# Moving small fp32 products of TensorE and adding identity products in a two-layer recurrent/attention/MoE kernel

## The chip, the core and the metric

The kernel runs on one core of one Trainium2 chip. The metric is the device time of one execution in microseconds (us), as the median of three runs. The profile is of one further execution.

## What is computed

A trunk of two layers over 256 tokens of width 1024, all in fp32. Layer 0 is a recurrent block (`rg_lru`) with a dense feed-forward part, layer 1 an attention with three branches and an MoE feed-forward part with 8 experts, two per token. After each feed-forward part comes an embedding gate. The parts that the change touches:

```python
# compressed branch of the attention: 15 blocks of keys, 16 heads of 64
dist_c = pos[:, None] - (cmp_start + CMP_BLOCK - 1)[None, :]
bias_c = tbl[rel_bucket(dist_c)].transpose(2, 3, 0, 1)
s_c = jnp.einsum('bsgrd,bcgd->bgrsc', q, k_cmp) + bias_c
p_c = masked_softmax(s_c, dist_c >= 0)
...
# routing of the MoE part
logits = (x @ w_router).astype(jnp.float32)
top_val, top_idx = lax.top_k(logits, TOP_K)
...
for e in range(N_EXPERTS):
    y = y + combine[..., e:e + 1] * swiglu(x, w_gu[e], w_down[e])
```

## The kernel before, in words

Every engine has its own instruction list, written out by hand; semaphores tie them together, and nothing is reordered by a scheduler. The weights come in chunks of 128x2048 fp32 (1 MB). A chunk goes through three steps: SyncE loads it into one of 7 buffers (`raw`), ScalarE rounds it to `whi` (`hi_to`, line 594), VectorE subtracts to get the rest `wlo` (`lo_to`, line 988). `whi` and `wlo` have 3 buffers each. TensorE then makes each product of three (`mm3` and its kin, lines 1579 to 1581 and 1608 to 1610): high by high, high by low, low by high. Chunks are counted along the whole program: `C_IN` and `C_OUT` for the recurrent block, `C_FFN`, `C_PG0` for the gate, `C_KV` and `C_W1` for the keys and values, `C_Q` for the queries (4 chunks), `C_WO` for the output of the attention (4 chunks), `C_RT` for the router, `C_MOE` for the experts. A chunk may be started on TensorE when `lo_done` has reached its number.

Small products stand between them, in plain fp32; TensorE runs each such product as two instructions (the profile counts 46 for the 23 bias products). Those of this change are

- the bias products (line 1787): 23 products of 33 rows by 16 columns, whose sums VectorE copies to `cbias` (line 1226);
- the compressed scores (line 1892): 32 products, 16 heads for each half of the tokens (`b` 0 and 1), 15 columns each. VectorE takes them in `compressed_logits` (lines 1289 to 1292);
- `keep_warm(bank, n)` (line 1590): n products of the 128x128 identity by itself, whose result nobody reads.

The attention loop runs over `n` = 0 to 31, one head of one half of the tokens each. In iteration n TensorE makes the scores of n+2 (line 1927), the transposes of n-1 (line 1940) and the weighted sums of n-3 (line 1953). VectorE adds the bias and takes the minimum (line 1357), ScalarE takes the exponent (line 875), VectorE or ScalarE copies the transposed probabilities (`PTs`). The compressed branch is interleaved: logits at n = 1, 2, masks at n = 3, 4, sums on TensorE at n = 5, 9, taken over by VectorE in `compressed_out` at n = 6, 10 (line 1310). The chunk `C_WO + 2` is rounded and subtracted in halves in this loop (`half_hi` at n = 10, 12, `half_lo` at n = 15, 16, line 998).

The recurrent block ends with VectorE's order `scan_of(0)`, `lo_to(9)`, `y_of(0)`, `inputs_of(1)`, `y_lo(0)`, `scan_of(1)`, `lo_to(10)`, `y_of(1)`, `y_lo(1)`, `lo_to(11)`. `yl_done` counts the two halves of y; TensorE waits for the first before chunk `C_OUT` and for the second before chunk `C_OUT + 2`.

Ahead of the experts stands the routing: logits, `sel` (line 1427), counts on TensorE (lines 2008 to 2012), positions and the matrix `Pm` on VectorE (lines 1439 to 1445), then `gather` (line 2020), whose result VectorE and ScalarE split into `xeh` and `xel` (line 1451), then the first expert product.

## Time and profile before

| | |
|---|---|
| median of three runs | 1585.06 us (1581.69, 1585.06, 1586.55) |
| the profiled execution's own time | 1585.86 us, its span 1584.0 us |
| mean granted TensorE clock, as a share of full speed | 0.982 |
| TensorE busy (matmuls) | 1537.5 us, 97% |
| VectorE, ScalarE busy | 1242.8 us (78%), 1029.9 us (65%) |
| DMA | 448.23 MB, mean 283 GB/s |

Times inside the execution are counted from the start of the span. TensorE's busy time is of pipelined instructions and says nothing about how full its array is; what matters are the stretches in which it issues nothing, the granted clock in a stretch, and how many instructions fit in it. The experts take the time from 549.5 us on; all that the change touches lies ahead of that.

### The profile page before, as it was taken

The numbers are of one execution on the slowest core, as the hardware profiler recorded it, in microseconds if no ns is written. First come the engines' busy times: TensorE is split into PE (matmuls) and PEld (weight loads), VectorE is DVE, ScalarE is ACT, GpSimd is POOL, SyncE is SP. The second block draws the span as 40 slices with busy tenths as digits, with TensorE's granted clock in tenths as the row PEclk, the third lists the DMA queues.
The fourth block names the chain that finished last, engine by engine and source line by source line (L and its number), as shares of the span: only waits on it lengthen the run. The fifth ranks groups of instructions, "written<-read, shape, count | busy, mean of one in ns | idle before, by whom it ended". The sixth has DMA issues, their size and how long they took to land.

```text
span 1584.0 us, 21582 instructions
## 1 busy us (share of the span) xinstructions
PE 1537.5 (97%) x8051; PEld 1301.1 (82%) x8051; DVE 1242.8 (78%) x1127; ACT 1029.9 (65%) x971; POOL 27.9 (2%) x39
## 2 busy tenths in 40 slices
PE   7899999999989799999999999999999999999997
PEld 7889999889978688888888888888888888888886
DVE  6864544567676688898898898898898899889886
ACT  5744444365465477777777777776776777777774
POOL 1000000010000100000000000000000000000000
PEclk9999999989889899999999999999999999999999
DMA  9559855455401489999999999999999999999970
GB/s 303 201 128 219 297 186 186 160 179 202 134 28 41 153 310 372 355 353 372 359 346 373 367 340 368 367 346 363 367 352 351 376 346 350 379 348 350 379 286 27
DMA packets 209374, 448.23 MB, mean 283 GB/s; under 512 B 9307, under 2 KB 53691, under 8 KB 209324
## 3 DMA queue, kind: packets, MB, share of 16 engines
q1 hardware_dynamic: 204780, 431.41, 76.7%
q0 software_dynamic: 4112, 15.34, 4.2%
q10 hardware_dynamic: 432, 0.79, 0.2%
q8 instruction: 35, 0.57, 0.2%
q14 instruction: 15, 0.12, 0.0%
HBM read 442.26 MB, written 5.24 MB: 283 GB/s over the span
## 4 chain that ended last, share of the span: by engine, by line
PE 89%; DVE 6%; ACT 2%; issue 1%; DMA 1%; SPq 1%; DVEq 0%; ACTq 0%
PE ps L1579 23%; PE ps L1581 23%; PE ps L1580 23%; PE ps L1608 4%; PE ps L1610 4%; PE ps L1609 4%; PE ps L2069 2%; DVE wlo L988 1%; DMA raw<-in_rg_w_in_dram 1%; PE ps L1953 1%; PE ps L1892 1%; PE ps L1597 1%; ACT whi L594 1%; PE ps L2042 1%; PE ps L2041 1%
## 5 line engine op out<-in xcount | busy, mean ns | idle before, releaser
L988 DVE TENSOR_TENSOR wlo<-raw,whi 128x2048 fp32r<-128x2048 f32 x409 | 931.9, 2281 | 241.4 <-ACT whi L594 239.1
L594 ACT ACTIVATE whi<-raw 128x2048 fp32r<-128x2048 f32 x409 | 780.0, 1909 | 359.9 <-PE ps L1581 258.0
L1579 PE MATMUL ps<-whi,xeh 128*128 128x512 f32 x896 | 359.1, 401 | 2.4 <-DVE xel L1451 2.4
L1581 PE MATMUL ps<-whi,xel 128*128 128x512 f32 x896 | 354.3, 395 | 0.0
L1580 PE MATMUL ps<-wlo,xeh 128*128 128x512 f32 x896 | 353.9, 395 | 0.0
L1581 PEld LDWEIGHTS ps<-whi,xel 128*128 128x128 f32 x896 | 168.5, 188 | 40.8
L1579 PEld LDWEIGHTS ps<-whi,xeh 128*128 128x128 f32 x896 | 168.4, 188 | 40.4 <-issue 2.6
L1580 PEld LDWEIGHTS ps<-wlo,xeh 128*128 128x128 f32 x896 | 168.6, 188 | 38.0
L1579 PE MATMUL ps<-whi,hth 128*128 128x512 f32 x448 | 178.5, 398 | 0.0
L1608 PE MATMUL ps<-xTh,whi 128*128 128x256 f32 x608 | 174.5, 287 | 3.3 <-ACT xrp L683 1.6
L1581 PE MATMUL ps<-whi,htl 128*128 128x512 f32 x448 | 177.2, 395 | 0.0
L1580 PE MATMUL ps<-wlo,hth 128*128 128x512 f32 x448 | 177.0, 395 | 0.0
L1610 PE MATMUL ps<-xTh,wlo 128*128 128x256 f32 x608 | 172.9, 284 | 0.0
L1609 PE MATMUL ps<-xTl,whi 128*128 128x256 f32 x608 | 172.9, 284 | 0.0
L1608 PEld LDWEIGHTS ps<-xTh,whi 128*128 128x128 f32 x608 | 117.6, 193 | 5.1 <-issue 4.4
L1609 PEld LDWEIGHTS ps<-xTl,whi 128*128 128x128 f32 x608 | 117.6, 193 | 0.5
L1610 PEld LDWEIGHTS ps<-xTh,wlo 128*128 128x128 f32 x608 | 117.5, 193 | 0.0
L1581 PEld LDWEIGHTS ps<-whi,htl 128*128 128x128 f32 x448 | 84.2, 188 | 20.4
L1579 PEld LDWEIGHTS ps<-whi,hth 128*128 128x128 f32 x448 | 84.2, 188 | 19.6
L1580 PEld LDWEIGHTS ps<-wlo,hth 128*128 128x128 f32 x448 | 84.2, 188 | 19.6
L1579 PE MATMUL ps<-whi,xTh 128*128 128x512 f32 (+1 forms) x128 | 47.5, 371 | 5.7 <-DVE xTl L1121 4.0
L1580 PE MATMUL ps<-wlo,xTh 128*128 128x512 f32 (+1 forms) x128 | 47.1, 368 | 0.0
(303 smaller groups left out, 1494.2 us busy)
## 6 DMA issues: line engine op xcount, KB each, us to landing
raw<-in_moe_w_gu_dram SPq DMA_DIRECT2D x224, 1024.0 KB, 5.1
raw<-in_moe_w_down_dram SPq DMA_DIRECT2D x112, 1024.0 KB, 5.1
raw<-in_ffn_w_gu_dram SPq DMA_DIRECT2D x24, 1024.0 KB, 6.4
raw<-in_ffn_w_down_dram SPq DMA_DIRECT2D x12, 1024.0 KB, 5.0
raw<-in_rg_w_in_dram SPq DMA_DIRECT2D x8, 1024.0 KB, 13.1
raw<-in_ple_w_gate_dram SPq DMA_DIRECT2D x8, 1024.0 KB, 5.0
raw<-in_rg_w_out_dram SPq DMA_DIRECT2D x4, 1024.0 KB, 13.2
raw<-in_nsa_w_q_dram SPq DMA_DIRECT2D x4, 1024.0 KB, 5.4
```

The source lines that it names most:

```text
L594: nc.scalar.activation(whi[:, n % SPL, 0:width], raw[:, n % RAW, 0:width], ACT.Copy)\
L988: v.tensor_tensor(wlo[:, n % SPL, 0:width], raw[:, n % RAW, 0:width], whi[:, n % SPL, 0:width].bitcast(F32), ALU.subtract).then_inc(lo_don ...
L1579: mm(to, sh, mh_, start=start, stop=False)
L1580: mm(to, sh, ml_, start=False, stop=False)
L1581: return mm(to, sl, mh_, start=False, stop=stop)
L1597: last = nc.tensor.transpose(ps[:, bank(t, h), P * k:P * k + P], xn[:, t, o:o + P], ident)
L1608: mm(to, wh[:, k, cs], xTh[:, k, :], start=a, stop=False)
L1609: mm(to, wh[:, k, cs], xTl[:, k, :], start=False, stop=False)
L1610: last = mm(to, wl[:, k, cs], xTh[:, k, :], start=False, stop=z)
L1892: last = mm(ps[:, 5 + 2 * b, NC * h:NC * h + NC], qs[h % 2][:, h // 2, P * b:P * b + P].bitcast(F32), kcd[:, NC * g:NC * g + NC], start=Tr ...
L1953: last = mm(ps[:, 4 + 2 * br + b, DH * (h % 8):DH * (h % 8) + DH], PTs[:, n % 2, o:o + P], vn[:, br, P * k + DH * (h // 8):P * k + DH * (h ...
L2069: last = nc.tensor.transpose(ps[:, 4, P * f:P * f + P], hm[:, j % 2, P * f:P * f + P], ident)
```

## The change

It has five parts.

1. The bias products go to two places. Blocks 0 to 8 stand ahead of the first product with `w_out`, each followed by one identity product; blocks 9 to 22 stay behind the gate products, with an identity product after every second. VectorE copies the two parts to `cbias` in `take_bias` (called twice), the first time between `y_lo(0)` and `inputs_of(1)`; and `y_of(0)` moves ahead of `lo_to(9)`, `y_lo(0)` ahead of `inputs_of(1)`.
2. Behind the second part of the bias products, two runs of 8 identity products stand among the transposes of `N_KV`.
3. The compressed scores are made by pairs of heads: 16 products between query chunks `C_Q + 2` and `C_Q + 3`, 8 after `C_Q + 3`, 8 after the first two scores of the loop. Their banks are now 2 and 3, so the first two transposes of the loop wait until VectorE has read them (`sc_done`).
4. Chunk `C_WO + 1` is no longer rounded and subtracted among the queries (`min(m // 2 + 3, 5)`) but in halves in the loop at the places of `C_WO + 2`, whose halves go to n = 18, 20 on ScalarE and n = 23, 24 on VectorE.
5. Identity products in the routing: 36 ahead of the wait for `sel`, 10 ahead of the wait for `Pm`, 12 behind `gather`.

```diff
@@ ScalarE
-                hi_to(C_Q + m // 2 + 3)
+                hi_to(C_Q + min(m // 2 + 3, 5))
...
-                if n in (10, 12):
-                    half_hi(C_WO + 2, n // 2 - 5)
+                if n in (10, 12, 18, 20):
+                    half_hi(C_WO + 1 + n // 17, 0 if n in (10, 18) else 1)
@@ VectorE
+            def take_bias(k, j0, j1):
+
+                dve.wait_ge(cb_ps, k)
+                for b in range(TB):
+                    first = 8 * (1 - b)
+                    c0, c1 = max(j0 - first, 0), min(j1 - first, NC)
+                    o = H * (first + c0)
+                    last = v.tensor_copy(cbias[:, b, :, c0:c1],
+                                         ps[:, 3, o:o + (c1 - c0) * H].rearrange("p (c h) -> p h c", h=H))
+                    if b and k == 1:
+                        last.then_inc(setup_ev, 1)
+                    else:
+                        link(last)
...
+            y_of(0)
             lo_to(9)
-            y_of(0)
+            y_lo(0)
+            take_bias(1, 0, 9)
             inputs_of(1)
-            y_lo(0)
             scan_of(1)
...
-                if n in (15, 16):
-                    half_lo(C_WO + 2, n - 15)
+                if n in (15, 16, 23, 24):
+                    half_lo(C_WO + n // 8 - (n + 1) % 2, (n + 1) % 2)
@@ TensorE
+            def compressed_bias(blocks, bank, every):
+
+                for j in blocks:
+                    at_ = 353 - CS * j
+                    last = mm(ps[:, bank, H * j:H * j + H], hotv[:, 1, at_:at_ + P], relb[:, :], start=True, stop=True)
+                    if j % every == 0:
+                        keep_warm(0, 1)
+                last.then_inc(cb_ps, 1)
...
+            compressed_bias(range(9), 3, 1)
+            pe.wait_ge(yl_done, 1)
+            w = arrive(C_OUT, 2)
+            rows_part(w, 0, low_banks, xTh, xTl, 0, True)
+            pe.wait_ge(setup_ev, 1)
+            rows_part(w, 0, low_banks, xTh, xTl, 1, True).then_inc(pe_used, 1)
...
-            compressed_bias(range(23)).then_inc(setup_ps, 1)
-            for t, h in quarters:
-                norm_T(N_KV, t, h)
+            compressed_bias(range(9, 23), 3, 2)
+            norm_T(N_KV, 0, 0)
+            norm_T(N_KV, 0, 1)
+            keep_warm(1, 8)
+            norm_T(N_KV, 1, 0)
+            norm_T(N_KV, 1, 1)
+            keep_warm(1, 8)
...
+            def compressed_scores(pairs):
+
+                for hp in pairs:
+                    pe.wait_ge(ql_done, 2 * hp + 2)
+                    for b in range(TB):
+                        for par in range(2):
+                            h = 2 * hp + par
+                            g = h // 8
+                            last = mm(ps[:, 2 + b, NC * h:NC * h + NC], qs[par][:, hp, P * b:P * b + P].bitcast(F32),
+                                      kcd[:, NC * g:NC * g + NC], start=True, stop=True)
+                        if hp == KD - 1:
+                            last.then_inc(sc_ps, 1)
...
+                if n == 2:
+                    pe.wait_ge(kcd_done, 1)
+                    pe.wait_ge(gt_done, 1)
+                    compressed_scores((0, 1, 2, 3))
+                if n == 3:
+                    compressed_scores((4, 5))
...
-                if n == 1:
-                    pe.wait_ge(gt_done, 1)
+                if n < 2:
+                    pe.wait_ge(sc_done, n + 1)
...
-            compressed_scores(0)
+            compressed_scores((6, 7))
...
             p_T(2, 2)
+            keep_warm(3, 36)
...
+            keep_warm(3, 10)
             pe.wait_ge(p_ready, 1)
             gather(0)
             gather(1, 6)
+            keep_warm(3, 12)
             pe.wait_ge(pTl_done, 2)
```

Three places of the order. VectorE at the end of the recurrent block; L1149 is `y_of`, L1136 `inputs_of`, L1121 `y_lo`, L1141 the scan, L1158 the copies of `take_bias`:

```order
 L1141 SCALAR_TENSOR_TENSOR r_<-a_,i_ 128x256 x4
-L988 TENSOR_TENSOR wlo<-raw,whi 128x2048
 L1149 TENSOR_TENSOR gg<-gg,r_ 128x1024
+L988 TENSOR_TENSOR wlo<-raw,whi 128x2048
+L1121 TENSOR_TENSOR xTl<-gg,xTh 128x1024
+L1158 COPY cbias<-ps 128x16
+L1158 COPY cbias<-ps 128x16x9
 L1136 SCALAR_TENSOR_TENSOR xrp<-xn,xrp 128x4x256
-L1121 TENSOR_TENSOR xTl<-gg,xTh 128x1024
 L1141 SCALAR_TENSOR_TENSOR xrp<-xn,xrp 128x256 x4
```

The first y product and its low half have moved ahead of `inputs_of(1)`, and two copies have come in between.

TensorE at the head of the attention loop before; L1610 is the last query product, L1927 and L1928 are scores, L1892 the compressed scores, L1940 transposes:

```order
L1610 MATMUL ps<-xTh,wlo 128x256
L1927 MATMUL ps<-kdh,q 128x256
L1928 MATMUL ps<-kdl,q 128x256
L1927 MATMUL ps<-kdh,q 128x256
L1928 MATMUL ps<-kdl,q 128x256
L1892 MATMUL ps<-kcd,q 128x15 x16
L1927 MATMUL ps<-kdh,q 128x256
L1928 MATMUL ps<-kdl,q 128x256
L1892 MATMUL ps<-kcd,q 128x15 x16
L1927 MATMUL ps<-kdh,q 128x256
```

The same place of the changed kernel, where L1622 is the last query product, L1897 the compressed scores, L1958 and L1959 the scores:

```order
L1622 MATMUL ps<-xTh,wlo 128x256
L1897 MATMUL ps<-kcd,q 128x15 x8
L1958 MATMUL ps<-kdh,q 128x256
L1959 MATMUL ps<-kdl,q 128x256
L1958 MATMUL ps<-kdh,q 128x256
L1959 MATMUL ps<-kdl,q 128x256
L1897 MATMUL ps<-kcd,q 128x15 x8
L1958 MATMUL ps<-kdh,q 128x256
```

Half of the compressed scores are left here; the other 16 products stand 48 query products earlier.

TensorE in the routing of the changed kernel; L1786 are transposes of the embedding, L1602 identity products, L2038 to L2042 the counts, L2050 `gather`:

```order
L1786 MATMUL ps<-sq,pn 128x128 x4
L1602 MATMUL ps<-sq 128x128 x36
L2038 MATMUL ps<-sel,sq 128x8
L2039 MATMUL ps<-sel,ones 128x8
L2040 MATMUL ps<-sel,sq 128x8
L2041 MATMUL ps<-sel,ones 128x8
L2042 MATMUL ps<-sel,ones 128x8
L1602 MATMUL ps<-sq 128x128 x10
L2050 MATMUL ps<-Pm,xn 128x128 x16
L1602 MATMUL ps<-sq 128x128 x12
L2082 TENSOR_LOAD metai
```

The three rows of identity products are new; the rest stands in the order that it had.

## Rows read from the trace of the kernel before

**Rows 1.** The page: TensorE's granted clock in 40 slices, tenths of full speed.

```profile
PEclk9999999989889899999999999999999999999999
```

**Rows 2.** TensorE's waits, whole span: us in total, times, longest us.

```profile
PE ps L1927 <- DVE nmx L1357: 6.2, 11, 0.8
...
PE ps L1892 <- DVE q L1268: 1.2, 1, 1.2
...
PE ps L1787 <- ACT psg L782: 0.8, 1, 0.8
```

**Rows 3.** Stretches: length, busy time (instructions) of each engine, granted clock, DMA.

```profile
73.90:80.80 6.90, 5.10 (x12) 4.07 (x13) 6.81 (x8) 3.26 (x6) 0.00 (x0) 0.51 0.40 137
343.40:347.00 3.60, 2.88 (x26) 2.88 (x26) 3.23 (x8) 3.50 (x8) 1.39 (x2) 1.00 0.00 0
347.00:360.70 13.70, 13.05 (x61) 12.64 (x61) 8.93 (x14) 6.28 (x8) 2.77 (x5) 0.50 0.73 240
421.40:425.50 4.10, 2.90 (x26) 2.90 (x27) 2.01 (x11) 1.98 (x9) 0.00 (x0) 1.00 0.77 256
425.50:446.00 20.50, 20.00 (x87) 18.79 (x86) 9.12 (x41) 5.58 (x23) 0.00 (x0) 0.50 0.01 1
...
534.70:545.00 10.30, 5.58 (x25) 5.48 (x26) 8.14 (x29) 2.50 (x3) 0.00 (x0) 0.50 0.49 190
```

**Rows 4.** Stretches of line 1892 alone; then identity products from 521.3 to 526.8.

```profile
422.60:425.50 2.90, 2.90 (x26) 2.90 (x27) 1.00 0.89 330
427.40:434.00 6.60, 6.60 (x32) 6.60 (x32) 0.50 0.00 1
...
L1590 PE MATMUL ps<-sq 128*128 128x128 f32 x48 | 5.5, 275 | 0.0
```

**Rows 5.** Timeline, end of the recurrent block: start, us, engine, line [idle before, releaser].

```profile
73.10 1.22 DVE L1136 SCALAR_TENSOR_TENSOR xrp<-xn,xrp 128x1024 f32<-128x1024 f32 x1
74.37 1.23 DVE L1121 TENSOR_TENSOR xTl<-gg,xTh 128x1024 fp32r<-128x1024 f32 x1
75.52 2.43 DVE L1141 TENSOR_TENSOR_SCAN xrp<-xn,xrp 128x256 f32<-128x256 f32 x4
75.70 0.77 PE L1579 MATMUL ps<-whi,xTh 128*128 128x512 f32 x1 [4.02 <-DVE xTl L1121]
...
82.54 1.23 DVE L1121 TENSOR_TENSOR xTl<-gg,xTh 128x1024 fp32r<-128x1024 f32 x1 [1.13 <-ACT xTh L733]
83.68 2.29 DVE L988 TENSOR_TENSOR wlo<-raw,whi 128x2048 fp32r<-128x2048 f32 x1
...
89.05 0.39 PE L1579 MATMUL ps<-whi,xTh 128*128 128x512 f32 x1
```

**Rows 6.** Timeline: the first product with `w_kv`.

```profile
355.78 0.55 PE L1608 MATMUL ps<-xTh,whi 128*128 128x256 f32 x1 [0.65 <-DVE xTl L1047]
```

**Rows 7.** Timeline of VectorE in the attention loop.

```profile
427.01 0.41 DVE L1289 TENSOR_TENSOR sc<-ps,cbias 128x240 f32<-128x240 f32 x1 [3.50 <-PE ps L1892]
...
446.36 1.29 DVE L1310 TENSOR_TENSOR xn<-ps,cf 128x512 f32<-128x512 f32 x2 [2.83 <-PE ps L1911]
...
466.52 1.22 DVE L998 TENSOR_TENSOR wlo<-raw,whi 128x1024 fp32r<-128x1024 f32 x1
```

**Rows 8.** Timeline of the routing, up to the first expert product.

```profile
538.14 0.59 PE L2008 MATMUL ps<-sel,sq 128*128 128x8 f32 x2 [4.31 <-DVE sel L1427]
...
540.56 0.17 DVE L1439 SCALAR_TENSOR_TENSOR rt<-ps,sel 128x16 f32<-128x16 f32 x1 [1.44 <-PE ps L2012]
...
541.19 0.48 DVE L1445 TENSOR_SCALAR Pm<-sq,posit 128x128 fp32r<-128x128 f32 x2
...
541.73 5.38 PE L2020 MATMUL ps<-Pm,xn 128*128 128x128 f32 x32 [1.28 <-DVE Pm L1445]
...
548.00 0.68 DVE L1451 TENSOR_TENSOR xel<-ps,xeh 128x512 fp32r<-128x512 f32 x1
549.54 0.49 PE L1579 MATMUL ps<-whi,xeh 128*128 128x512 f32 x1 [2.44 <-DVE xel L1451]
```

More of the change, by code:

```diff
@@ L995, in half_lo @@
                 else:
-                    dve.wait_ge(hi_half, 1)
+                    dve.wait_ge(hi_half, n - C_WO)
                 cs = slice(CH // 2 * part, CH // 2 * (part + 1))
@@ L1222, in _ @@
                 xT_lo(N_KV, t, h)
-            dve.wait_ge(setup_ps, 3)
-            for b in range(TB):
-                o = 8 * H * (1 - b)
-                link(v.tensor_copy(cbias[:, b, :, :], ps[:, 3, o:o + NC * H].rearrange("p (c h) -> p h c", c=NC)))
+            take_bias(2, 9, 23)
             v.tensor_scalar(cmask[:, :, :], cbias[:, :, 0, :], NEG / 10, None, ALU.is_gt).then_inc(setup_ev, 1)
@@ L1263, in _ @@
             for m in range(KD):
-                lo_to(C_Q + m // 2 + 3)
+                lo_to(C_Q + min(m // 2 + 3, 5))
                 for par in range(2):
@@ L1288, in compressed_logits @@
                 dve.wait_ge(sc_ps, b + 1)
-                link(v.tensor_tensor(sc[:, b, :, :], ps[:, 5 + 2 * b, 0:H * NC].rearrange("p (h c) -> p h c", c=NC),
+                link(v.tensor_tensor(sc[:, b, :, :], ps[:, 2 + b, 0:H * NC].rearrange("p (h c) -> p h c", c=NC),
                                      cbias[:, b, :, :], ALU.add))
@@ L1715, in _ @@
                 in_block(blk)
-            pe.wait_ge(gelu_done, 4)
-            pe.wait_ge(yl_done, 1)
-            for n in range(2):
-                rows_product(C_OUT + n, 2 * n, low_banks, xTh, xTl, n == 0).then_inc(pe_used, 1)
-            pe.wait_ge(yl_done, 2)
-            rows_pair(C_OUT + 2, 4, low_banks, xTh, xTl, between=N_FFN0)
+            def compressed_bias(blocks, bank, every):
[5 more added lines that the diff above has]
+                last.then_inc(cb_ps, 1)
+            pe.wait_ge(gelu_done, 4)
             pe.wait_ge(relb_in, 16)
@@ L1725, in _ @@
             pe.wait_ge(hot_in, 16)
+            compressed_bias(range(9), 3, 1)
[4 more added lines that the diff above has]
+            rows_part(w, 0, low_banks, xTh, xTl, 1, True).then_inc(pe_used, 1)
+            rows_product(C_OUT + 1, 2, low_banks, xTh, xTl, False).then_inc(pe_used, 1)
+            pe.wait_ge(yl_done, 2)
+            rows_pair(C_OUT + 2, 4, low_banks, xTh, xTl, between=N_FFN0)
             pe.wait_ge(x_upd, 1)
@@ L1781, in _ @@
             rows_pair(C_PG0 + 2, 4, low_banks, xTh, xTl)
-            def compressed_bias(blocks):
-                for j in blocks:
-                    at_ = 353 - CS * j
-                    last = mm(ps[:, 3, H * j:H * j + H], hotv[:, 1, at_:at_ + P], relb[:, :], start=True, stop=True)
-                return last
-            pe.wait_ge(psg_done, 4)
-            compressed_bias(range(23)).then_inc(setup_ps, 1)
-            for t, h in quarters:
-                norm_T(N_KV, t, h)
+            pe.wait_ge(psg_done, 4)
+            compressed_bias(range(9, 23), 3, 2)
[5 more added lines that the diff above has]
+            keep_warm(1, 8)
             def narrow_product(n, to, ready=None):
@@ L1821, in _ @@
             transposed_product(C_KV + 1, 0, ps[:, 2, 0:S])
-            pe.wait_ge(setup_ev, 1)
+            pe.wait_ge(setup_ev, 2)
             value_rows(C_KV + 1, 3).then_inc(pe_used, 1)
@@ L1885, in _ @@
                     compressed()
-            def compressed_scores(b):
-                if b == 0:
-                    pe.wait_ge(ql_done, 2 * KD)
-                for h in range(H):
-                    g = h // 8
-                    last = mm(ps[:, 5 + 2 * b, NC * h:NC * h + NC], qs[h % 2][:, h // 2, P * b:P * b + P].bitcast(F32),
-                              kcd[:, NC * g:NC * g + NC], start=True, stop=True)
-                last.then_inc(sc_ps, 1)
+                if n == 2:
[4 more added lines that the diff above has]
+                    compressed_scores((4, 5))
             def compressed_probs(b):
                 pe.wait_ge(ec_done, b + 1)
-                pe.wait_ge(sc_done, TB)
                 if b:
@@ L1971, in _ @@
                     scores(n + 2)
-                if n == 0:
-                    compressed_scores(1)
                 if n:
@@ L1989, in _ @@
             weighted(NA - 1)
-            pe.wait_ge(lo_half, 1)
+            pe.wait_ge(lo_half, 2)
             rows_product(C_WO, 0, low_banks, q0, q1, True, ready=(oT_done, 2)).then_inc(pe_used, 1)
```

## Prediction

> **What bounds the kernel now.** I read four views in this order. First the page's row of TensorE's clock [rows 1]: it is at full speed (2.4 GHz) in nearly all of the span, and the slices in which it is not lie ahead of the experts. From 549.5 us on the experts run at full clock and TensorE issues without a wait that the view of waits shows, so the change can only move the time at which they start. Second, stretch by stretch, where the clock is at its lower level (1.2 GHz) [rows 3]: 6.9 us behind the recurrent block, 13.7 us at the key/value products, 20.5 us at the head of the attention loop, 10.3 us in the routing. Third, what stands ahead of each fall. Twice it is small products without a gap: 26 bias instructions up to 347.0 and 26 compressed scores up to 425.5 [rows 3]. Twice it is a wait, 4.02 us for the low half of y [rows 5] and 4.31 us for `sel` [rows 8]. Fourth the waits [rows 2]: 1.2 us for the last query, 0.8 us for the gate, and in the loop 6.2 us in 11 waits for VectorE's line 1357, so there VectorE sets part of the pace.
>
> Two paces are needed. A compressed score at full clock takes 2.90/26 = 0.112 us per instruction and at half clock 6.6/32 = 0.206; an identity instruction 5.5/48 = 0.114 [rows 4]. Each product is two instructions. So a product of 15 columns costs TensorE what one of 128 costs. The skill's page "TensorE: Matmul & The Clock Gate" (Back-to-back issue gap) gives a floor of about 25 ns between narrow matmuls; by it the 64 score instructions would need an estimated 1.6 us and not 7.2, and the change would have little to save there. The trace disagrees: 0.112 us, near the 107 ns that the same page (LDWEIGHTS) gives for loading 128 columns.
>
> **The change part by part** (minus is a gain, against the profiled execution's 1585.86 us).
>
> *End of the recurrent block.* TensorE is idle from 75.70 - 4.02 = 71.7 on [rows 5]. Now 9 bias and 9 identity products stand there, 36 instructions x 0.113 = 4.1 us, so it is free at 75.75, as late as before, although `yl_done` comes 1.27 us earlier (`inputs_of(1)`, 73.10 to 74.37, leaves its place). The gain can only be the clock: 5.1 us of the 6.9 us at half clock hold products [rows 3, 5], worth 2.5 us. But VectorE now waits for the bias sums until about 75.8 and copies them (estimate 0.5 us, by the two `Pm` operations of 0.48 us in [rows 8]), then `inputs_of(1)` starts at 76.3 instead of 73.10. From there to `y_lo(1)` it was 82.54 - 73.10 = 9.44 us, of which `y_lo(0)` takes 75.52 - 74.37 = 1.15 with it: 76.3 + 8.3 = 84.6, its chunk split is done 1.1 + 2.3 us later, at 88.0. The third chunk's products began at 89.05 [rows 5]. Bounds 0 and -2.5; I take -1.0, what VectorE's chain leaves. If the clock falls here all the same, it is +0.1.
>
> *Key/value products.* The bias products began at 344.1 [rows 3]. Now 28 + 14 instructions x 0.113 = 4.7 us, 16 transposes of 128 columns at the identity's pace 1.8 us, and 32 identity instructions 3.65 us: 354.3, at full clock. The first product was at 355.78 [rows 6], so -1.5; the rounding and splitting of the third quarter lie under the last 8 identity products. With the clock kept, the products from 355.78 to 360.7 run at full speed: 4.9 us at half, -2.4. Together -3.9. No row shows whether small products with an identity product after every second one hold the clock. If it falls once more for the shortest time seen, 6.9 us, that costs half of it, 3.4, and leaves -0.5. Those are the bounds; I take -3.9, since a third of these instructions and all of the 5.4 us behind them are full products, and before there was none until 351.
>
> *Queries and compressed scores.* From 421.4 to 434.0 TensorE had 1.2 us of wait, 64 score instructions (partly at half clock) and one pair of loop scores [rows 2 to 4]. Without the wait and at full clock it is 7.2 + 0.2 us instead of 12.6: -5.2. The wait goes because neither ScalarE nor VectorE has the chunk `C_WO + 1` between the last queries; all other waits of the moved products are long met. But what was hidden comes out: the first logits (three operations of 0.41 us with their gaps, 1.3 us [rows 7]) used to lie beside the second half of the scores, and are now on VectorE's path, on which scores, masks and copies of the first iterations stand. TensorE's compressed sums, for which VectorE idled 2.83 us before `compressed_out` at 446.36 [rows 7], are as slow as the clock: I expect a fall here as before, since 7 us of small products and waits stand with few full products. So -5.2 + 1.3 = -3.9. The moved halves of `C_WO + 2` add 2 x 1.22 us to VectorE's list at n = 23, 24 [rows 7]; bounds 0 and +2.4, I take +1.4, as the loop goes at VectorE's pace in only part of its iterations. ScalarE's halves have room. Sum -2.5.
>
> Against it stands the new place. 32 score instructions without a break, 3.6 us, now lie among dense query products. Falls came after 26 of them [rows 3]. One short fall costs half of what it covers of chunk `C_Q + 3`; between 0 and 6.9/2 = 3.4 us, I take +2.0.
>
> *Routing.* 36 identity products are 72 x 0.114 = 8.2 us, and the wait they fill is 4.31 us [rows 4, 8]. They start at 533.8 and end at 541.9, so the counts start 3.8 us later than at 538.14. What is given back: the 10 count instructions at full clock, 10 x (0.206 - 0.112) = 0.9, so line 1439 moves from 540.56 by +2.8. From there VectorE's list is the path: it has work without a pause from `Pm` at 541.19 to `xel` at 548.00, so a faster `gather` buys nothing. The 10 identity products (2.3 us from 543.0) end at 545.3, 0.8 us behind `Pm`, and the last 12 end at 551.6, ahead of the 549.54 + 2.8 = 552.3 of the first expert product. Bounds +2.8 and, if the register load waits for the last identity product and 2.44 us follow as before, 554.0 or +4.5. I take +2.8.
>
> *Loads.* Buffers of `C_WO + 1` and `C_WO + 2` come free later, in the loop at about 467 and 479. The chunks that follow into them are for the experts at 549.5; 70 us cover the 1 MB each. Nothing.
>
> Sum: -1.0 - 3.9 - 2.5 + 2.0 + 2.8 = -2.6, so 1583.3 us against the profiled 1585.86. The median of the runs is 0.8 us below that execution, so the forecast is 1582.5 us: no change that can be told (0.3%, or 4.8 us, is about what a measurement of this kernel can tell).
>
> **Rivals.**
>
> *The clock holds, through the queries and perhaps the loop.* Then +2.0 goes, and with sums and small products at full clock another -2.0: -6.6, or 1578.5 us (1580.5 if only the queries hold). For it: in the loop from 446.0 on the clock held with waits in it [rows 1, 2]. Against: every gap-free run of small products in the trace ended in a fall [rows 3]. The skill's page on the clock gate (What's actually happening) says that activity of the PE array releases the throttle; if the moved products counted as such it would hold, and by this trace they don't. Chance 0.25.
>
> *It falls behind the gate products all the same:* -2.6 + 3.4 = +0.8, 1585.9 us. For it: two thirds of the 42 instructions are still small. Chance 0.20.
>
> *It falls in the queries and stays low into the loop, slower than before.* The place is the 16 products between chunks `C_Q + 2` and `C_Q + 3`. Behind them come 5.6 us of products and then again small ones and waits; the fall of 20.5 us [rows 3] is of that kind. From about 418 to 434 at half clock 16 us lose 8: -4.6 + 8.0 = +3.4, 1588.5 us. It decides from 9.2 us of half clock on. Chance 0.10.
>
> *The identity products of the routing add up* to +4.5 instead of +2.8: -0.9, 1584.2 us. Chance 0.08.
>
> The forecast itself has 0.37, with a range of its own from 1580.5 to 1584.5. The range for 8 in 10 is 1577.5 to 1588. Faster by over 0.3% (below 1580.3) takes most of the first rival and a little of the forecast: 0.27. Slower by over 0.3% is the tail of the third: 0.07. Within: 0.66.
>
> **What would show it.** The first chunk with `w_out` starts near 75.8 at full clock and the third near 88.0. The first key/value product starts about 2.5 us earlier than before (1.0 of it inherited) with no half clock behind it. Line 1892's successor has 32, 16 and 16 instructions at 0.112 us, no wait for the last query, and `compressed_out` about 7 us earlier than 446.36. The counts start about 8 us behind the transposes of the embedding, with no wait for `sel`; from line 1427 to the first expert product it takes 2.8 us longer than 549.54 - 538.1. I am wrong if the identity products run faster than 0.114 us, if the clock's falls lie elsewhere, or if VectorE's chain at the end of the recurrent block is not what holds the third chunk.

## The result: 1593.5 us, slower by 0.5%

The changed kernel takes 1593.46 us (median of 5 runs, 1591.47 to 1593.81); the kernel before, run beside it, 1585.72 us (1581.69 to 1586.55). The ratio is 1.0051 with a 95% interval of 1.0036 to 1.0065. The profiled execution took 1593.51 us, its span is 1591.7 us against 1584.0. The forecast was 1582.5 us, with 1577.5 to 1588 us as its range for 8 in 10.

First the stages. Four landmarks of TensorE are enough: the first transposes of the norm behind the recurrent block, those of the norm of layer 1's attention, those of the norm ahead of the experts, and the first expert product. In the kernel before (start, us, then the instruction; its first expert product is in [rows 8]):

```profile
97.60 0.66 PE L1597 MATMUL ps<-sq,xn 128*128 128x128 f32 x4 [0.24 <-DVE xn L1041]
...
385.70 1.91 PE L1597 MATMUL ps<-sq,xn 128*128 128x128 f32 x16
...
517.66 0.66 PE L1597 MATMUL ps<-sq,xn 128*128 128x128 f32 x4 [0.20 <-DVE xn L1041]
```

and in the changed kernel, with the first product of keys and values (L1620) and of the experts (L1591) among them:

```profile
101.42 0.66 PE L1609 MATMUL ps<-sq,xn 128*128 128x128 f32 x4 [0.23 <-DVE xn L1041]
...
364.67 0.36 PE L1620 MATMUL ps<-xTh,whi 128*128 128x256 f32 x1
...
392.45 1.91 PE L1609 MATMUL ps<-sq,xn 128*128 128x128 f32 x16
...
522.78 0.66 PE L1609 MATMUL ps<-sq,xn 128*128 128x128 f32 x4 [0.20 <-DVE xn L1041]
...
557.16 0.49 PE L1591 MATMUL ps<-whi,xeh 128*128 128x512 f32 x1 [0.56 <-issue]
```

| stage, by its last landmark | before | after | difference | forecast |
|---|---|---|---|---|
| recurrent block (to 97.60 / 101.42) | 97.6 | 101.4 | +3.8 | -1.0 |
| gate, keys and values (to 385.70 / 392.45) | 288.1 | 291.0 | +2.9 | -3.9 |
| queries and attention (to 517.66 / 522.78) | 132.0 | 130.3 | -1.6 | -2.5 + 2.0 |
| routing (to 549.54 / 557.16) | 31.9 | 34.4 | +2.5 | +2.8 |
| sum | | | +7.6 | -2.6 |

The two later stages came out near what was forecast. All of the miss lies in the two stages that hold the bias products: together they are 11.6 us above their forecast, the later two 1.4 us below. This is TensorE at the end of the recurrent block (L1733 are the bias products, L1602 the identity products, L1591 the first product with `w_out`):

```profile
72.28 0.39 PE L1733 MATMUL ps<-relb,hotv 33*128 33x16 f32 x2
72.60 0.49 PE L1602 MATMUL ps<-sq 128*128 128x128 f32 x2
73.02 0.39 PE L1733 MATMUL ps<-relb,hotv 33*128 33x16 f32 x2
...
77.46 0.57 PE L1733 MATMUL ps<-relb,hotv 33*128 33x16 f32 x2
...
79.67 0.77 PE L1591 MATMUL ps<-whi,xTh 128*128 128x512 f32 x1
```

The starts tell it. From 73.02 to 77.46 there are six rounds of four instructions, 0.74 us each, where the forecast has 4 x 0.113 = 0.45. The 36 instructions end at 79.67 and not at 72.28 + 4.1 = 76.4. The clock is at its upper level in these six rounds; it falls behind them, within the last two. VectorE in the same stretch:

```profile
74.02 1.22 DVE L1121 TENSOR_TENSOR xTl<-gg,xTh 128x1024 fp32r<-128x1024 f32 x1
79.33 0.53 DVE L1158 COPY cbias<-ps 128x16 f32<-128x16 f32 x2 [4.09 <-PE ps L1733]
79.77 1.22 DVE L1136 SCALAR_TENSOR_TENSOR xrp<-xn,xrp 128x1024 f32<-128x1024 f32 x1
...
88.05 1.23 DVE L1121 TENSOR_TENSOR xTl<-gg,xTh 128x1024 fp32r<-128x1024 f32 x1 [1.13 <-ACT xTh L733]
```

The low half of y is ready at 75.25, so TensorE's products with `w_out` now wait for nothing but the small products ahead of them. VectorE stands idle for 4.09 us for the last bias sum, and the second low half starts at 88.05 where it was at 82.54 [rows 5].

The stretches of the changed kernel (length, busy time and instructions of PE, PEld, DVE, ACT, POOL, granted clock, DMA): both bias blocks, the two falls at them, the two falls at the queries, and the routing.

```profile
72.28:79.67 7.39, 7.39 (x38) 6.05 (x37) 3.27 (x4) 4.04 (x7) 0.00 (x0) 0.86 0.44 142
77.50:84.40 6.90, 6.90 (x20) 5.63 (x20) 4.97 (x8) 0.00 (x0) 0.00 (x0) 0.51 0.15 54
348.24:358.30 10.06, 10.06 (x43) 8.68 (x44) 4.69 (x11) 3.08 (x8) 4.16 (x6) 0.62 0.62 193
350.60:360.80 10.20, 10.20 (x41) 9.12 (x41) 3.48 (x8) 2.00 (x5) 3.29 (x5) 0.50 0.86 274
425.70:429.10 3.40, 3.40 (x18) 3.40 (x18) 0.00 (x0) 0.00 (x0) 0.00 (x0) 0.50 0.00 0
435.90:449.60 13.70, 12.98 (x52) 11.41 (x52) 9.12 (x41) 6.91 (x29) 0.00 (x0) 0.50 0.00 1
538.70:546.80 8.10, 8.10 (x75) 8.10 (x74) 4.99 (x19) 2.50 (x3) 0.00 (x0) 1.00 0.72 261
```

The second bias block ends where the transposes behind it start:

```profile
358.09 1.91 PE L1609 MATMUL ps<-sq,xn 128*128 128x128 f32 x8
```

So its 42 instructions take 9.9 us (4.7 were forecast), in a stretch with a mean clock of 0.62 of full. At both blocks the clock fell all the same, although TensorE had no wait in them: 6.9 and 10.2 us at the lower level, where it was 6.9 and 13.7 [rows 3]. Only in the routing did it hold.

### The profile page after: what moved, and what is told of

Same layout as the page of the kernel before. It is cut to its first block, busy times and chain, and to the rows that moved or that the text cites. A ratio compares the mean times of both kernels' runs of the same rounds, so it can differ in the third digit from the quotient of the medians.

```text
span 1591.7 us, 21946 instructions
## 1 busy us (share of the span) xinstructions
PE 1556.1 (98%) x8231; PEld 1317.6 (83%) x8231; DVE 1242.6 (78%) x1130; ACT 1029.6 (65%) x972; POOL 27.9 (2%) x39
## 4 chain that ended last, share of the span: by engine, by line
PE 90%; DVE 4%; DMA 3%; ACT 2%; issue 1%; SPq 1%; DVEq 0%; ACTq 0%
PE ps L1591 23%; PE ps L1593 23%; PE ps L1592 23%; PE ps L1620 4%; PE ps L1622 3%; PE ps L1621 3%; DMA raw<-in_ffn_w_gu_dram 2%; PE ps L1602 2%; PE ps L2101 2%; DMA raw<-in_rg_w_in_dram 1%; DVE wlo L988 1%; PE ps L1984 1%; ACT whi L594 1%; PE ps L1609 1%; PE ps L1733 1%
## 5 line engine op out<-in xcount | busy, mean ns | idle before, releaser
L1591 PE MATMUL ps<-whi,xeh 128*128 128x512 f32 x896 | 359.1, 401 | 0.6 <-issue 0.6
L1593 PE MATMUL ps<-whi,xel 128*128 128x512 f32 x896 | 354.3, 395 | 0.0
L1591 PEld LDWEIGHTS ps<-whi,xeh 128*128 128x128 f32 x896 | 168.4, 188 | 38.5 <-issue 0.7
L1591 PE MATMUL ps<-whi,hth 128*128 128x512 f32 x448 | 178.5, 398 | 0.0
L1620 PE MATMUL ps<-xTh,whi 128*128 128x256 f32 x608 | 174.2, 287 | 3.5 <-ACT xrp L683 2.2
L1622 PE MATMUL ps<-xTh,wlo 128*128 128x256 f32 x608 | 172.6, 284 | 0.0
L1620 PEld LDWEIGHTS ps<-xTh,whi 128*128 128x128 f32 x608 | 117.2, 193 | 4.9 <-issue 4.3
L1622 PEld LDWEIGHTS ps<-xTh,wlo 128*128 128x128 f32 x608 | 117.2, 193 | 0.0
L1591 PEld LDWEIGHTS ps<-whi,hth 128*128 128x128 f32 x448 | 84.2, 188 | 19.6
L1591 PE MATMUL ps<-whi,xTh 128*128 128x512 f32 (+1 forms) x128 | 47.5, 371 | 1.6 <-DVE xTl L1047 1.6
```

Source lines behind the costliest of these rows:

```text
L1591: mm(to, sh, mh_, start=start, stop=False)
L1593: return mm(to, sl, mh_, start=False, stop=stop)
L1620: mm(to, wh[:, k, cs], xTh[:, k, :], start=a, stop=False)
L1622: last = mm(to, wl[:, k, cs], xTh[:, k, :], start=False, stop=z)
```

## The experiments

The name of each theory stands in the expectations. The diffs are against the changed kernel unless said otherwise. Ratios are to the kernel before, run beside each; its median beside them was between 1585.3 and 1586.4 us, so that medians of kernels not run side by side can be compared to about 1 us only.

**The bias products alone.** Only the identity products among them are left out; those of the other places stay.

```diff
-                    if j % every == 0:
-                        keep_warm(0, 1)
```

> The changed kernel without the identity products among the bias products (the 9 + 7 of them are left out, nothing that the output needs); the bias products stay divided over the two places. All theories: the 18 and 28 bias instructions then take 0.112 us each, 2.0 and 3.2 us, instead of 7.4 us for 36 and 9.8 us for 42 instructions. The first w_out product starts at about 75.4 (79.7 in the changed kernel), as y_lo is done at 75.25. Theory that the alternation is what the change lost: the whole is 5 to 8 us faster than the changed kernel, about 1587 us, level with before. Rival, that the time was lost to VectorE's new order and its wait for the bias sums: it stays above 1590. The clock may fall in both places, as no identity product holds it.

Measured: 1580.30 us (1578.57 to 1582.44, 6 runs), ratio 0.9962 [0.9950, 0.9975]. That is 13 us less than the change, for 32 instructions in two places, and more than the 5 to 8 us that the theory gave: something besides the alternation went with them. Its landmarks, and the stretch of TensorE at the recurrent block:

```profile
72.11 2.18 PE L1733 MATMUL ps<-relb,hotv 33*128 33x16 f32 x18
75.12 0.50 PE L1591 MATMUL ps<-whi,xTh 128*128 128x512 f32 x1 [0.83 <-DVE xTl L1121]
...
95.95 0.66 PE L1609 MATMUL ps<-sq,xn 128*128 128x128 f32 x4 [0.23 <-DVE xn L1041]
...
381.44 1.91 PE L1609 MATMUL ps<-sq,xn 128*128 128x128 f32 x16
...
511.80 0.66 PE L1609 MATMUL ps<-sq,xn 128*128 128x128 f32 x4 [0.20 <-DVE xn L1041]
...
546.10 0.49 PE L1591 MATMUL ps<-whi,xeh 128*128 128x512 f32 x1 [0.47 <-issue]
```

The 18 bias instructions, neighbours of their own kind, start 0.11 us apart, and TensorE then waits 0.83 us for VectorE. The stages against before are -1.7, -2.6, -1.6 and +2.4 us: the last two are about those of the changed kernel, so in this pair of traces the cost lies in the first two.

**What makes them dear.** Three kernels keep their number and change one property: contracted rows, the PSUM bank (there each identity product also stands ahead of its bias product instead of behind it), the order.

```diff
-                        keep_warm(0, 1)
+                        mm(ps[:, 0, 0:P], ident[0:NB + 1, :], ident[0:NB + 1, :], start=True, stop=True)
```

> The changed kernel with its 9 + 7 identity products among the bias products cut to the 33 rows that the bias products contract (33x128 by 33x128, same bank, same 128 columns). Theory R (each change between 33 and 128 contracted rows costs TensorE about 0.08 us): the 36 instructions at 72.3 take 4.1 us (0.112 each) instead of 7.4, and the 42 behind the gate products 4.8 us at full clock; the whole is about 4 to 7 us faster than the changed kernel. Theory B (the change of bank between bias and identity products costs it) and theory C (the change between 16 and 128 columns costs it): 0.19 us each and no change of the whole, 1593 us.

Measured: 1586.81 us (1583.27 to 1587.72, 10 runs), ratio 1.0005 [0.9995, 1.0015]. The 36 instructions stand from 72.13 to 76.34, 0.11 us each. Bank and columns still alternate here, 16 against 128 columns, so neither of the two is what costs. The second low half of y, the second bias block, and the fall of the clock at it:

```profile
84.85 1.23 DVE L1121 TENSOR_TENSOR xTl<-gg,xTh 128x1024 fp32r<-128x1024 f32 x1 [1.13 <-ACT xTh L733]
...
344.22:351.19 6.97, 6.97 (x42) 6.75 (x42) 4.69 (x11) 3.08 (x8) 4.16 (x6) 0.68 0.43 134
346.70:356.90 10.20, 10.20 (x49) 9.98 (x49) 3.93 (x8) 1.87 (x5) 3.16 (x5) 0.50 0.86 287
```

The second block takes 7.0 us instead of 9.9, but the clock falls at it for the same 10.2 us.

```diff
                 for j in blocks:
                     at_ = 353 - CS * j
+                    if j % every == 0:
+                        mm(ps[:, bank, 384:384 + P], ident, ident, start=True, stop=True)
...
-                    if j % every == 0:
-                        keep_warm(0, 1)
```

> The changed kernel with the identity products among the bias products of 128 rows as they are, but written to bank 3, in columns that the bias does not use, and each placed ahead of its bias product instead of behind it. Theory B (the change of bank costs it): the 36 instructions take 4.1 us. Theories R (rows) and C (columns): 0.19 us each as in the changed kernel, 7 us, and 1593 us for the whole.

Measured: 1591.87 us (1590.75 to 1593.52, 6 runs), ratio 1.0038 [1.0025, 1.0050]. The block ends at 79.7 as before. The bank does not explain it.

```diff
-                    if j % every == 0:
-                        keep_warm(0, 1)
                 last.then_inc(cb_ps, 1)
+                keep_warm(0, sum(j % every == 0 for j in blocks))
```

> The changed kernel with the same 9 + 7 identity products, but in one run behind the bias products of each place instead of among them. Theory R, B and C alike: one change instead of one per product, so 36 instructions in 4.2 us and 42 in 4.8 us at full clock. The copies of the bias sums are then early too (the last sum is there 2.0 us after the start), so VectorE's chain no longer waits: third w_out chunk at about 88 instead of 91; the whole 5 to 8 us faster than the changed kernel. If instead a 128-column product is slow next to any small one, the time stays near 1593. The clock may fall once more behind the gate products.

Measured: 1582.91 us (1581.65 to 1586.01, 10 runs), ratio 0.9986 [0.9977, 0.9996]. Same instructions, other order:

```profile
72.09 2.18 PE L1733 MATMUL ps<-relb,hotv 33*128 33x16 f32 x18
74.20 2.27 PE L1602 MATMUL ps<-sq 128*128 128x128 f32 x18
76.23 0.48 PE L1591 MATMUL ps<-whi,xTh 128*128 128x512 f32 x1
```

36 instructions in 4.1 us with one change between the kinds, 7.4 us with 17. Neither kind is dear; the change from one to the other is. The whole is 10.6 us faster than the changed kernel, again more than the 5 to 8 us expected.

**Which change of rows costs.** 33 against 128 rows costs and 33 against 33 doesn't. Two more kernels give the identity products 64 and 65 rows.

```diff
-                        keep_warm(0, 1)
+                        mm(ps[:, 0, 0:P], ident[0:64, :], ident[0:64, :], start=True, stop=True)
```

> As after, but the identity products among the bias products contract 64 rows instead of 128 (33 rows left these 36 products at 0.112 us each and the kernel at 1586.8 us; 128 rows at about 0.2 us each and the kernel at 1593.5 us). Theory S, that every change of the number of contracted rows between neighbours costs the extra 0.09 us: 36 instructions take 7.3 us again, time 1593.5 us (1591 to 1595). Rival Q, that 33 rows are handled as 64, so that there is no change to pay for: 36 instructions in 4.1 us, time 1586.8 us (1585.5 to 1588). Rival L, that the extra is in proportion to the rows: some 5 us for the 36, time about 1588.5 us.

Measured: 1586.06 us (1583.16 to 1588.49, 10 runs), ratio 1.0003 [0.9992, 1.0014].

```diff
-                        keep_warm(0, 1)
+                        mm(ps[:, 0, 0:P], ident[0:65, :], ident[0:65, :], start=True, stop=True)
```

> As after, but the identity products among the bias products contract 65 rows. At 64 rows 36 instructions took 4.0 us and the kernel 1586.1 us; at 128 rows 7.4 us and 1593.5 us. Theory H, that 33 and 64 rows belong to one half of the array's rows and a 65th row makes it the whole, so that every change between them costs: 36 instructions in 7.3 us, time 1593.5 us (1591 to 1595). Rival N, that it is the number of 128 rows, or the whole identity tile, that costs, or that the cost grows with the rows: 1586 to 1588 us.

Measured: 1593.62 us (1591.66 to 1594.58, 4 runs), ratio 1.0045 [1.0029, 1.0060]. First 64 rows, then 65, each with its stretch:

```profile
72.74 0.29 PE L1733 MATMUL ps<-relb,hotv 33*128 33x16 f32 x2
...
73.19 0.29 PE L1733 MATMUL ps<-relb,hotv 33*128 33x16 f32 x2
...
72.19:76.41 4.22, 4.22 (x38) 4.10 (x37) 3.16 (x3) 4.06 (x7) 0.00 (x0) 1.00 0.28 67
344.34:351.80 7.46, 7.46 (x42) 7.29 (x42) 4.69 (x11) 3.09 (x8) 4.17 (x6) 0.63 0.48 141
```

```profile
72.85 0.39 PE L1733 MATMUL ps<-relb,hotv 33*128 33x16 f32 x2
...
73.59 0.39 PE L1733 MATMUL ps<-relb,hotv 33*128 33x16 f32 x2
...
72.11:79.40 7.29, 7.29 (x38) 5.95 (x37) 3.27 (x4) 4.05 (x7) 0.00 (x0) 0.87 0.45 144
```

A round of four takes 0.45 us at 64 rows and 0.74 us at 65, as at 128. One row more costs 7.6 us of kernel time. Two changes to a round: 0.29 / 2 = 0.15 us for each on average, at full clock. The Trainium skill ("TensorEngine Tiling (Array Packing)", Key Properties) states that changing the tiling mode, not just the tile, drains TensorE, and its list of configurations has row tiles of 32, 64 and 128 rows; the runs agree with such a drain between 33 or 64 rows and 65 or 128, though no row of a trace shows the mode in which a product ran. The price of 0.15 us is that of these runs.

**The routing.** All three groups of identity products left out, on top of the bias products alone.

```diff
-            keep_warm(3, 36)
...
-            keep_warm(3, 10)
...
-            keep_warm(3, 12)
```

> Leaves out the identity products among the bias products and also the three groups of 36, 10 and 12 in the routing. Against the kernel with only the first left out (1580.3 us). Theory D, that the routing groups lie on the path for what the trace of after shows (the routing grew by 2.5 us): the time is 1577.8 us (1577 to 1579), though TensorE's granted clock then falls in the routing as it did in the kernel before, at 534.7 to 545.0. Rival D0, that the clock kept high there pays for the groups: 1580.3 us or more (1579.5 to 1582).

Measured: 1577.78 us (1577.32 to 1579.28, 4 runs), ratio 0.9952 [0.9935, 0.9968], 2.5 us less by the medians. The intervals of the two ratios overlap; that the groups cost this much is read from the routing's stage. In its trace the wait for `sel` is back, the clock falls from 528.05 to 538.29, and the experts still start earlier after the norm (31.8 us from 509.42) than with the groups (34.3 us):

```profile
509.42 0.66 PE L1609 MATMUL ps<-sq,xn 128*128 128x128 f32 x4 [0.20 <-DVE xn L1041]
...
529.90 0.59 PE L2035 MATMUL ps<-sel,sq 128*128 128x8 f32 x2 [4.31 <-DVE sel L1439]
...
533.48 6.11 PE L2047 MATMUL ps<-Pm,xn 128*128 128x128 f32 x32 [1.28 <-DVE Pm L1457]
541.26 0.50 PE L1591 MATMUL ps<-whi,xeh 128*128 128x512 f32 x1 [1.67 <-DVE xel L1463]
```

These three waits are the measure for a group that fits; the next kernel cuts the groups to them.

```diff
-            keep_warm(3, 36)
+            keep_warm(3, 18)
...
-            keep_warm(3, 10)
+            keep_warm(3, 5)
...
-            keep_warm(3, 12)
+            keep_warm(3, 6)
```

> Leaves out the identity products among the bias products, and cuts the routing groups from 36, 10 and 12 to 18, 5 and 6, two instructions of 0.11 us each: 4.0, 1.1 and 1.3 us, each a little under the wait that stood in its place without any group (4.3, 1.3 and 1.7 us). Against 1577.8 us with no routing groups at all. Theory F, that a group inside its wait costs nothing and keeps TensorE's granted clock at 2.4 GHz: the 10 count products take 1.1 us instead of 2.1, the 32 gather products 3.5 instead of 5.8, together 3.4 us less: 1574.4 us (1573.5 to 1576). Rival F0, that VectorE's chain behind them sets the end and only the waits grow: 1577.8 us. Rival F1, that the groups delay TensorE's answer to each release by an instruction or two as well: 1578.5 us or more.

Measured: 1578.25 us (1577.66 to 1579.88, 5 runs), ratio 0.9953 [0.9939, 0.9967]: no gain over none at all.

```profile
508.93 0.66 PE L1609 MATMUL ps<-sq,xn 128*128 128x128 f32 x4 [0.20 <-DVE xn L1041]
...
524.94 4.18 PE L1602 MATMUL ps<-sq 128*128 128x128 f32 x36
531.98 3.84 PE L2048 MATMUL ps<-Pm,xn 128*128 128x128 f32 x32
...
539.76 0.50 PE L1591 MATMUL ps<-whi,xeh 128*128 128x512 f32 x1 [2.61 <-DVE xel L1463]
...
541.30:544.70 3.40, 3.40 (x10) 2.63 (x9) 0.00 (x0) 0.67 (x1) 0.00 (x0) 0.50 0.00 0
```

Theory F had 1574.4 us, and half of it holds: `gather` takes 3.8 us instead of 6.1, and the experts start 30.8 us after the norm instead of 31.8. But `gather` was not what VectorE waited for: of its 2.3 us and the 1 us of the counts only 1.0 arrives, as the wait for `xel` grows from 1.67 to 2.61 us beside a longer group. Then the clock falls right behind that wait, for 3.4 us within the first expert products, which takes 1.7 us back.

**No identity product at all, and a longer third group.** Leaving the two groups of 8 at the key/value transposes out as well:

```diff
-            keep_warm(1, 8)
```

> Leaves out the identity products among the bias products and the two groups of 8 among the transposes of the key/value norm. Against 1580.3 us with only the first left out. Theory: the two groups lie in waits for the transposes' copies, so nothing is saved: 1580.3 us (1579.5 to 1581) with the first key/value product at 353.6 us again. Rival 1: they hold the last transposes back, and 0.9 to 1.8 us are saved: 1578.5 to 1579.4 us. Rival 2: without them the granted clock stays at its lower level into the key/value products and 2 to 5 us are lost: 1582 to 1585 us.

Measured: 1580.66 us (1579.20 to 1581.10, 6 runs), ratio 0.9965 [0.9953, 0.9978]: in time they are worth nothing either way. The first key/value product starts at 351.14, 2.5 us earlier than with them, but at the lower clock, which lasts until 355.0; the theory that it would stand at 353.6 again was wrong in that. That its time came out right is luck: two effects that it did not have cancel.

> Leaves out all the identity products that the change added: among the bias products, among the key/value transposes and in the routing. What is left is the division of the bias products and the scores among the query products. The key/value groups alone were worth nothing (1580.7 against 1580.3 us), the routing groups alone 2.5 us: 1577.8 us (1577 to 1579). Rival, that with two or three low stretches of the granted clock more they add up to a loss of their own: 1579.5 us or more.

Measured, with every added identity product left out: 1577.05 us (1576.33 to 1578.54, 5 runs), ratio 0.9945 [0.9931, 0.9958]. This is the rearrangement by itself, and most of its gain goes with the clock: ahead of the experts TensorE has 34.4 us at the lower level in this trace (five stretches, the longest 10.3 us) and 51.4 us in the kernel before [rows 3]. Half of the 17.0 us between them is 8.5 us, an estimate, beside 9.3 us between the medians. That the one makes the other is argued from the two traces.

The next kernel has the routing's groups back, of 18, 5 and 17; its diff is against the one without any.

```diff
+            keep_warm(3, 18)
...
+            keep_warm(3, 5)
...
+            keep_warm(3, 17)
```

> No identity products among the bias products and the key/value transposes; in the routing groups of 18, 5 and 17, two instructions of 0.11 us each. With 18, 5 and 6 a wait of 2.6 us was left ahead of the first expert product, and the granted clock fell just behind it, at 541.3 to 544.7, so that the first 24 instructions of the experts took 7.0 us instead of 5.5. Against 1577.1 us without any identity product. Theory: 17 instead of 6 fill that wait (3.7 us) and keep the clock: 1.5 us less than with the short group, 1575.6 us (1574.5 to 1576.7). Rival: what TensorE then does sooner waits on VectorE's chain or on a weight further on, and nothing is gained: 1577.1 us (1576.5 to 1578.5).

Measured: 1576.63 us (1574.57 to 1577.89, 5 runs), ratio 0.9945 [0.9931, 0.9960].

```profile
537.34 3.96 PE L1602 MATMUL ps<-sq 128*128 128x128 f32 x34
541.48 0.49 PE L1591 MATMUL ps<-whi,xeh 128*128 128x512 f32 x1 [0.18 <-issue]
```

The wait of 2.61 us is filled, the experts start 541.48 - 510.63 = 30.85 us after the norm, and no fall follows. In the trace that is 1 us better than no groups; in the time it can't be told from them (0.4 us, with the intervals on top of each other). Both kernels beat the one before by 0.55%.

**The scores among the queries.** The bias products alone, and the compressed scores and the halves of `C_WO + 1` put back as they were.

```diff
-                hi_to(C_Q + min(m // 2 + 3, 5))
+                hi_to(C_Q + m // 2 + 3)
...
-                if n == 2:
-                    pe.wait_ge(kcd_done, 1)
-                    pe.wait_ge(gt_done, 1)
-                    compressed_scores((0, 1, 2, 3))
-                if n == 3:
-                    compressed_scores((4, 5))
...
-            compressed_scores((6, 7))
+            compressed_scores(0)
```

> Leaves out the identity products among the bias products and puts the compressed scores, the halves of the first output weight and the early copies of the last query weight back as they were in the kernel before; only the bias products in two places, the two groups of 8 and the routing groups of the change are left. Against 1580.3 us. Theory: the scores among the query products are worth what the stages of after against before show from the first query product to the end of attention, 1.5 us: 1581.8 us (1581 to 1583). Rival: worth the 3.6 us that the 64 products of 0.112 us outside the query products once took, less nothing: 1583.9 us or more. Other rival: worth nothing, as the clock falls among the queries instead of after them: 1580.3 us (1579.5 to 1580.9).

Measured: 1584.44 us (1580.67 to 1587.20, 10 runs), ratio 0.9995 [0.9984, 1.0005]. By the medians this part of the change is worth 4.1 us, more than the 1.6 us of the stage table and the 1.5 us of the theory. The two profiled executions don't show it: both took about 1582.5 us, the one at the low end of its kernel's runs, the other at the high end. The wait for the last query is back in this kernel:

```profile
419.60 3.74 PE L1912 MATMUL ps<-kcd,q 128*128 128x15 f32 x32 [1.22 <-DVE q L1280]
```

The third stage of the table of landmarks, the queries and the attention, stands in all traces. Its length goes by the time at the lower clock in it:

| compressed scores | kernels | at the lower clock | stage |
|---|---|---|---|
| as before | the one before | 20.5 us | 132.0 us |
| as before | this one | 13.7 us | 128.9 us |
| moved | the changed one, bias alone, same bank | 17.1 us | 130.3 to 130.4 us |
| moved | 33 rows, grouped, no key/value groups, none at all, third group longer | 13.7 us | 128.9 to 129.8 us |
| moved | 64 rows, 65 rows, no routing groups, sized groups | 10.2 us | 127.8 to 128.2 us |

At 13.7 us the scores as before are no slower than the moved ones. So the traces show no gain of the move but by the clock. The recorded mean clocks fit this: 0.988 to 0.992 in nine of these ten runs (0.941 in one, of 1583.78 us, which does not fit), 0.992 to 0.994 in the six of the bias products alone. The medians are apart, also by the ratios; whether the old place of the scores makes the clock fall for longer, or these runs only happened so, stays open.

## Why the prediction was wrong

**The step that failed** is the size of one term, used twice: "36 instructions x 0.113 = 4.1 us" at the recurrent block and "28 + 14 instructions x 0.113 = 4.7 us" behind the gate. Both paces that went into it, 0.112 and 0.114 us [rows 4], are of runs of one kind. In the change the kinds alternate between 33 and 128 rows, and the two blocks took 7.4 and 9.9 us. With 33 rows in both kinds they took 4.2 and 7.0 us, so 3.2 and 2.9 us are the alternation's; the other 2.3 us of the second block are the clock's. No row of the trace before has two such kinds in alternation, so the cost wasn't shown there, and the sum should have had a bound for it; it had none above 0.113 per instruction.

**A second step failed beside it:** "With the clock kept" at the key/value products. The clock fell there for 10.2 us, and it did so too in the kernel with 33 rows, where nothing alternates in rows: 1586.8 us, 4.3 us above the forecast. So of the 11 us between 1582.5 and 1593.5 us some 7 go away with the changes of rows, by the medians, and 4 do not. No rival had a time above 1588.5 us.

**End of the recurrent block**, -1.0 forecast, +3.8 measured. The mechanism was seen: TensorE is kept busy past the low half of y, and VectorE's copies of the bias sums hold `inputs_of(1)` back. With 3.3 us more in the block VectorE's list moves by about as much: `inputs_of(1)` stands at 79.77 instead of the 76.3 of the forecast, `y_lo(1)` at 88.05 instead of 84.6. The kernel with 33 rows has the forecast's pace, and there VectorE's chain stands where the forecast has it (`y_lo(1)` at 84.85, forecast 84.6), but the clock fell for 3.4 us and the stage gave -0.1. Without the identity products it gave -1.7 us with no fall and, in the kernel without any, -0.6 us with one of 6.8 us. So the chain was priced rightly, and the -1.0 hung on a clock that held.

**Key/value products**, -3.9 forecast, +2.9 measured. The block has 5.2 us more than forecast, and the clock, which I took to hold, fell from 350.6 to 360.8; the first key/value product starts at 364.67 instead of 354.3. With 33 rows, and the same 10.2 us at the lower clock, the stage gave +1.4: of the 6.8 us between forecast and measurement 5.3 are there without a change of rows. The reason given, that a third of the instructions are full products, was wrong: the fall comes in the midst of them. With the bias products alone the stage gave -2.6, with a fall of its own, from 346.4 to 349.8. The rival of a fall behind the gate products was right about the fall, took it for 6.9 us instead of 10.2, and had no price for the changes of rows; its 1585.9 us is near the 1586.8 us of the kernel with 33 rows.

**Queries and compressed scores**, -0.5 with the fall, -1.6 measured. TensorE's part goes by the forecast's steps: 32 instructions, then 3.4 us at the lower clock within `C_Q + 3` (the fifth stretch above), as was taken for it, 16 and 16 instructions without a wait for the last query, and the sums in the loop at the lower clock. The short fall halves 3.4 us, so it cost an estimated 1.7, near the 2.0 taken. The rival in which the clock stays low from 418 into the loop did not happen: it recovers for 6.8 us in between. That the sum came out 1.1 us off is partly luck: the same code gave between -1.6 and -4.2 us in this stage in the twelve traces that have it, by how long the clock was low.

**Routing**, +2.8 forecast, +2.5 measured, and the same 2.5 us again when the groups are left out. The rows of the changed kernel:

```profile
538.79 8.20 PE L1602 MATMUL ps<-sq 128*128 128x128 f32 x72
546.83 0.29 PE L2038 MATMUL ps<-sel,sq 128*128 128x8 f32 x2
...
550.18 3.74 PE L2050 MATMUL ps<-Pm,xn 128*128 128x128 f32 x32
553.75 2.84 PE L1602 MATMUL ps<-sq 128*128 128x128 f32 x24
```

72 instructions take 8.0 us in a gap of 4.3, the clock holds, and `gather` is quicker by 2.3 us without use. One sentence of this step was off: the third group does not end ahead of the release of the first expert product but decides it (0.56 us of "issue" and no wait for `xel`); it is in the measured 2.5.

**How the 13.2 us between 1593.5 and 1580.3 divide.** Leaving the rows' changes out (64 rows) gives 7.4; grouping the same number of products, 3.2 more; leaving them out, 2.6 more. Only the first is the change of rows, and not all of it: from the changed kernel to the one with 64 rows the traces give 3.8 us in the stage of the recurrent block, 1.4 in that of the keys and values, and 2.1 in the attention, where the code is the same and the clock was low for 10.2 instead of 17.1 us. Grouping gives two things at once. VectorE no longer waits for the bias sums (1.03 us with 64 rows) and its `inputs_of(1)` starts 1.2 us earlier, at 75.41; and the clock falls at the gate from 345.9 to 349.3 instead of from 346.3 to 356.5. The stages are 1.7 and 3.3 us shorter for it, and the attention 1.1 us longer. Which of the two makes how much of the 3.2 us is argued from the two traces, not tried by itself.

## What to carry to other kernels

A small product put among others is priced by its neighbours as well: where the number of contracted rows goes from 33 to above 64 and back, TensorE pays about 0.15 us at each change at full clock (fp32, measured with 65 and 128 rows against 33), more than the instruction itself, so such products are kept together or given rows on one side of 64. A filler for TensorE's clock is to be no longer than the wait that it fills, and only what the next engine is waiting for counts as given back: 36 identity products in a gap of 4.3 us cost 2.5 us, the same at half the number cost none and gained at most 1. Before a fill is added, time the kernel without any: here the rearrangement of the work alone was the gain, and every identity product took from it or did nothing that the time shows. And before a stage's difference is put down to a change, its time at the lower clock is compared as well: the 1.6 us gained in the attention stage are not there between kernels with the same time at the lower clock.

## What the runs showed that was not expected

The clock does not follow from an absence of waits. Of two kernels whose recurrent block differs only in the identity products, the one with them and no wait fell to 1.2 GHz at 77.5 for 6.9 us; the one without them, which waits 0.83 us in the same place, did not fall there at all. And it is not fixed by the instructions: of six further kernels with the very same ones up to there as the latter, it stayed up in two, fell for 3.4 us in three and for 6.8 us in one. Stretches at half clock that come and go like this are worth microseconds, and the ten runs of one kernel (the scores as before) reached from 1580.67 to 1587.20. The mean granted clock of each run goes with its time: of these ten, three at 0.991 or 0.992 took 1580.67 to 1582.56 us and four at 0.988 took 1586.58 to 1587.20. In the grouped kernel seven at 0.992 or 0.993 took 1581.65 to 1583.00 us, three at 0.990 or 0.991 took 1584.28 to 1586.01. The two groups of the first kernel are 0.003 to 0.004 apart. As the lower level is half of the upper, that is 9.5 to 12.7 us more at it, of which half is lost: 4.8 to 6.3 us, an estimate, beside the 5.0 us between the groups' means. What makes the clock fall in one run and not in the other stays open. A forecast of such a fall within one stage rests on less than the price of the instructions around it, and two traces alone don't settle it.
